# Reordering the gated first joints, the score chain and the kept keys, and multiplying the gated attention's value pieces as whole 32-bit numbers

### Which function is being tuned?

```python
h = rmsnorm(x, g_mix)                     # x: 1024 frames x 1024 channels
z = h @ W_in                              # q_a k_a v_a lr_a gate_a | q_b k_b v_b gate_b | m_a m_b
log_a = log_sigmoid(lr_a @ w_alpha + b_alpha) / 16
# A: gated linear attention in chunks of 64, b = cumulative log_a within the chunk, 4 heads of 128 keys, 256 values
qd, kd = q_a * exp(b), k_a * exp(-b);  qi, ki = q_a * exp(-b), k_a * exp(b)
attn = where(causal, qd @ kd.T, qi @ ki.T);  o_a = attn @ v_a + qd @ state
y_a = (rmsnorm(o_a) * silu(gate_a)) @ w_out_gla
# B: stick-breaking attention, 8 heads of 128, strictly causal
s = q_b @ k_b.T * 128 ** -0.5
w = exp(log_sigmoid(s) + sum over later keys before t of log_sigmoid(-s));  o_b = w @ v_b
y_b = (o_b * silu(gate_b)) @ w_out_sb
x = x + (sigmoid(m_a) * y_a + sigmoid(m_b) * y_b) @ w_out
x = x + sigmoid(rmsnorm(x, g_ple) @ W_pg) * (p @ W_pe)
out = rmsnorm(x, g_final)
```

### Which lines change?

Six things are done. The value pieces `wva` join those multiplied whole: no HIGH and LOW, and the weighed sums `ah` are kept once as 32-bit numbers with the channel's gain, by ACT alone, so one 32-bit product takes the place of three. The keys of the gated heads 2 and 3 go through half banks and are copied by ACT to two buffers (`kept`), from which DVE reads. The score products of the gated heads are made later and thinner between the pieces: head 0 in the keys of head 3, heads 1 and 2 in `qb`, the end of head 2 and head 3 in the first pieces of `ga`; they alternate between two PSUM areas. Six pieces of `ga` come ahead of all `wkt` pieces, and two behind them. In the score chain the ACT, DVE and PE lists are put in another order, with the turns of the blocks at other places. The first key piece is split in two steps.

```diff
-    EARLY_GATE = 3
-    GATE_AFTER = {1: [3], 3: [4], 5: [5], 7: [6, 7]}
-    stream_rows("ga", "w_in", GA, range(EARLY_GATE))
-    for h in range(SH):
-        stream_rows("wkt", "wk_t", 0, [h])
-        stream_rows("ga", "w_in", GA, GATE_AFTER.get(h, []))
+    GATE_AHEAD = 6
+    stream_rows("ga", "w_in", GA, range(GATE_AHEAD))
+    stream_rows("wkt", "wk_t", 0, range(SH))
+    stream_rows("ga", "w_in", GA, range(GATE_AHEAD, KD))
...
-    WHOLE = ("wkt", "wvb")
+    WHOLE = ("wkt", "wvb", "wva")
...
-            result(("scores", h), "A", 2)
+            result(("scores", h), "AB"[h % 2], 2)
...
@@ tensor: gated joints
             for k in range(KD):
-                if k == KD // 2:
-                    gate_logits(1)
                 mm = multiply("qa", k, hTo, [at("qa")[:, 0:QKW]], QKW)
             fills(mm, "qa")
+            gate_logits(1)
...
-                    if half == 1 and k >= 1:
-                        score_steps(0, 2 * (k - 1), 2 * k)
-            score_steps(0, 2 * (KD - 1), SCORE_STEPS)
...
-                    n = KD * half + k - 4
+                    n = KD * half + k - 1
                     if n >= 0:
-                        score_steps(1, 2 * n, 2 * n + 2)
+                        score_steps(0, n, n + 1)
 
             for i in range(KD):
                 half_piece("qb", i, hTo)
-                if i < 3:
-                    score_steps(2, 5 * i, 5 * i + 5)
-                if i >= 4:
-                    score_steps(3, 4 * (i - 4), 4 * (i - 4) + 4)
+                if i < 5:
+                    score_steps(1, 3 * i, 3 * i + 3)
+                else:
+                    score_steps(2, 3 * (i - 5), 3 * (i - 5) + 3)
...
-
-            for i in range(EARLY_GATE):
+            for i in range(GATE_AHEAD):
                 first_gate_piece(i)
-            is_taken(pe, ("qb", 1))
-            transpose_half("qbT", 1, qnb)
+                if i < 2:
+                    score_steps(2, 3 * i + 9, 3 * i + 12)
+                else:
+                    score_steps(3, 4 * (i - 2), 4 * (i - 2) + 4)
+                if i == 2:
+                    is_taken(pe, ("qb", 1))
+                    transpose_half("qbT", 1, qnb)
             for h in range(SH):
                 for k in range(KD):
                     key_query(h, k)
-                for i in GATE_AFTER.get(h, []):
-                    first_gate_piece(i)
+            for i in range(GATE_AHEAD, KD):
+                first_gate_piece(i)
...
@@ tensor: score chain
+            TURN_IN = {3: 0, 4: 1, 6: 2}
             for i, g in enumerate(GROUPS):
                 if i == NB - 2:
                     gate_pieces(GATES[0:1])
-                sb_scores(g, i - 3 if i >= 3 else None)
-            gate_pieces(GATES[1:2])
-            turn_weights(NB - 3)
-
+                sb_scores(g, TURN_IN.get(i))
+            turn_weights(3)
+            gate_pieces(GATES[1:3])
+            turn_weights(4)
...
             weigh_sb(0, "w1", 1)
-            turn_weights(NB - 2)
-            gate_pieces(GATES[2:3])
-            turn_weights(NB - 1)
+            turn_weights(5)
             gate_pieces(GATES[3:4])
+            turn_weights(6)
+            turn_weights(7)
+            pe.wait_ge(at_low, NB)
+            weigh_gla(0)
             is_taken(pe, ("w", 1, 0))
             is_taken(pe, ("w", 0, 0))
             weigh_sb(0, "w0", 0)
-            pe.wait_ge(at_low, NB)
-            weigh_gla(0)
...
@@ tensor: values
                 n = piece_of["wva", k]
-                is_split(n)
+                piece_in(pe, n)
                 is_taken(pe, ("ah", k))
                 for h in range(GH):
-                    for a, b in PASSES:
-                        mm = t.matmul(at("o_a")[:, h * DV:(h + 1) * DV], (ahl if a == LO else ahh)[k % 2][:, h, :],
-                                      weight(n, b, h * DV, DV), start=k == 0 and h % 2 == 0 and (a, b) == PASSES[0],
-                                      stop=k == KD - 1, skip_group_check=True)
+                    mm = t.matmul(at("o_a")[:, h * DV:(h + 1) * DV], ah[k % 2][:, h, :],
+                                  raw(n)[:, h * DV:(h + 1) * DV], start=k == 0 and h % 2 == 0,
+                                  stop=k == KD - 1, skip_group_check=True)
...
@@ scalar: kept keys, and the order of the gated joints
+            def keep_keys(h, half):
+                is_full(act, ("k", h, half))
+                frees(copy(kept[h - KEYS_KEPT][:, half * BANK:(half + 1) * BANK], at(("k", h, half))[:, :]),
+                      ("k", h, half))
+
+            high_parts("ka", 2)
             gate_logs(0)
-            high_parts("ka", 2)
-            gate_logs(1)
+            high_parts("ka", 3)
             is_full(act, "qa")
             is_taken(act, "rs_own")
             frees(copy(qna[:, :], at("qa")[:, 0:QKW], query_rs), "qa")
+            gate_logs(1)
             decays(0)
...
-            def high_gla(k):
+            def take_gla(k):
 
                 is_full(act, ("ah", k))
-                halves(copy(ahh[k % 2][:, :, :].rearrange("p h (g t) -> p h g t", t=OWN),
-                            at(("ah", k))[:, :].rearrange("p (g h t) -> p h g t", h=GH, t=OWN)), ("ah", k))
+                if k >= 2:
+                    is_used(act, piece_of["wva", k - 2])
+                frees(copy(ah[k % 2][:, :, :].rearrange("p h (g t) -> p h g t", t=OWN),
+                           at(("ah", k))[:, :].rearrange("p (g h t) -> p h g t", h=GH, t=OWN), gain[:, k:k + 1]),
+                      ("ah", k))
...
@@ vector: value pieces no longer split; heads 2 and 3 read the kept keys
-                if k:
-                    low_pieces("wva", k - 1)
...
-                is_halved(dve, ("ah", k))
-                by_head = "p h (g t) -> p h g t"
-                frees(rest(ahl[k % 2][:, :, :].rearrange(by_head, t=OWN),
-                           at(("ah", k))[:, :].rearrange("p (g h t) -> p h g t", h=GH, t=OWN),
-                           ahh[k % 2][:, :, :].rearrange(by_head, t=OWN)), ("ah", k))
...
+                if h >= KEYS_KEPT:
                     for half in range(2):
-                        is_full(dve, ("k", h, half))
-                        c = slice(half * BANK, (half + 1) * BANK)
-                        ins = v.tensor_tensor(enb[i][:, c], at(("k", h, half))[:, :], enb[i][:, c], ALU.mult)
-                    done_(ins)
+                        is_taken(dve, ("k", h, half))
+                    k_ = kept[h - KEYS_KEPT][:, :]
+                    done_(v.tensor_tensor(enb[i][:, :], k_, enb[i][:, :], ALU.mult))
+                    v.tensor_tensor(eb[i][:, :], k_, eb[i][:, :], ALU.mult)
```

More of the change, by code:

```diff
@@ L123, in weight_plan @@
     stream_halves("pg", "w_ple_gate")
-    return pieces, piece_of, HALF_ORDER, ends_of, GATES, gates_of, EARLY_GATE, GATE_AFTER, LATE_1, LATE_2
+    return pieces, piece_of, HALF_ORDER, ends_of, GATES, gates_of, GATE_AHEAD, LATE_1, LATE_2
 def by_partition(w):
@@ L170, in hybrid_block @@
     Q_SCALE = float(P) ** -0.5
-    pieces, piece_of, HALF_ORDER, ends_of, GATES, gates_of, EARLY_GATE, GATE_AFTER, LATE_1, \
+    pieces, piece_of, HALF_ORDER, ends_of, GATES, gates_of, GATE_AHEAD, LATE_1, \
         LATE_2 = weight_plan(D, QKW, RANK, GH, DV, PK)
@@ L182, in hybrid_block @@
                ("ple", 1): ("pe", 1)}
-    KEYS_IN_TURNS = 2
-    last_of.update({("ka", h): ("k", h) if h != KEYS_IN_TURNS else ("k", h, 1) for h in range(GH)})
+    KEYS_KEPT = 2
+    last_of.update({("ka", h): ("k", h) if h < KEYS_KEPT else ("k", h, 1) for h in range(GH)})
     last_of.update({("wkt", h): ("qp", h) for h in range(SH)})
@@ L282, in hybrid_block @@
     qna = place("qna", [P, QKW], R1 + 62)
-    qnb = place("qnb", [P, D], R1 + 24)
+    qnb = place("qnb", [P, D], R1 + 52)
+    kept = [place(f"kept{i}", [P, T], R1 + at_) for i, at_ in enumerate((52, 24))]
     AT = place("AT", [P, NB * (NB * GW + GW)], R2)
@@ L299, in hybrid_block @@
     wh = [place(f"wh{i}", [P, SH, P], R1 + 4 * i) for i in range(2)]
-    ahh = [place(f"ahh{i}", [P, GH, P], R1 + 8 + 2 * i, F32R) for i in range(2)]
-    ahl = [place(f"ahl{i}", [P, GH, P], R0 + at_, F32R) for i, at_ in enumerate((14, 37))]
+    ah = [place(f"ah{i}", [P, GH, P], R1 + 8 + 2 * i) for i in range(2)]
     ATh = place("ATh", [P, NB * NB * GW], R1 + 24, F32R)
@@ L374, in hybrid_block @@
         turn("qa")
-        turn(("k", KEYS_IN_TURNS, 0))
+        turn(("k", KEYS_KEPT, 0))
         turn("qaT")
-        result(("k", KEYS_IN_TURNS, 1), "T1")
+        result(("k", KEYS_KEPT, 1), "T1")
+        turn(("k", KEYS_KEPT + 1, 0))
+        turn(("k", KEYS_KEPT + 1, 1))
         for h in range(GH):
@@ L386, in hybrid_block @@
         for h in range(SH):
-            result(("qp", h), "BA"[h % 2], 1, 2)
+            result(("qp", h), "AB"[h % 2], 1, 2)
         for i, g in enumerate(GROUPS):
             result(("z", g), "AB"[i % 2])
[L390 to L395, removed]
+        for g in GROUPS:
+            if g == 2:
+                turn(("w1", 0))
```

(192 more changed lines are left out.)

80 lines of the change are left out of this document (23 added, 57 removed).

### Where does the old version spend its time?

One profiled execution on the slowest core, in us unless ns is written; L12 is line 12 of the kernel. 1 busy time (PEld: TensorE's weight loads), 2 busy tenths in 40 slices (PEclk: granted clock), 3 DMA queues, 4 the chain that ended last, 5 costly groups with the idle time before them and its releaser, 6 DMA issues.

```text
span 441.8 us, 6295 instructions; the slowest of 8 cores (425.6 to 441.8 us)
## 1 busy us (share of the span) xinstructions
PE 404.9 (92%) x2160; PEld 351.8 (80%) x2160; DVE 258.4 (58%) x319; ACT 230.1 (52%) x346; POOL 26.6 (6%) x18
## 2 busy tenths in 40 slices
PE   0999898999979999999899999999999998986982
PEld 0668677888969989999779989899999987864772
DVE  2893689687437605655666363504324169867974
ACT  2973785554345505567484272312324488546675
POOL 1020030000000010000101110201110000000000
PEclk9989996899988888898799898999999988889897
DMA  6991320003858820004113655822447789898601
GB/s 199 330 324 53 99 93 0 1 1 134 267 167 254 260 111 1 0 2 143 47 49 109 224 191 169 257 70 89 142 139 256 273 245 289 274 296 282 233 1 48
DMA packets 19273, 67.68 MB, mean 153 GB/s; under 512 B 2265, under 2 KB 2905, under 8 KB 19242
## 3 DMA queue, kind: packets, MB, share of 16 engines
q1 hardware_dynamic: 18810, 67.01, 46.8%
q10 hardware_dynamic: 432, 0.27, 0.2%
HBM read 66.74 MB, written 0.52 MB: 152 GB/s over the span
## 4 chain that ended last, share of the span: by engine, by line
PE 73%; ACT 10%; DVE 8%; issue 5%; DMA 2%; POOL 0%; ACTq 0%; DVEq 0%; SPq 0%; POOLq 0%
PE psT L989 11%; PE psC L697 7%; PE psT L1000 7%; PE psB L741 5%; PE psB L722 3%; PE psB L1010 3%; PE psA L741 3%; PE psC L922 3%; PE psA L959 3%; PE psA L1021 3%; PE psT L722 3%; PE psB L959 2%; DVE LOW L618 2%; PE psC L722 2%; PE psT L756 2%
## 5 line engine op out<-in xcount | busy, mean ns | idle before, releaser
L618 DVE TENSOR_TENSOR LOW<-RAW,HIGH 128x1024 fp32r<-128x1024 f32 x74 | 87.4, 1217 | 12.6 <-ACT HIGH L1107 12.3
L1107 ACT ACTIVATE HIGH<-RAW 128x1024 fp32r<-128x1024 f32 x74 | 74.5, 1054 | 4.0 <-DMA RAW<-in_tiles 3.7
L989 PE MATMUL psT<-WT,hnh 128*128 128x512 f32 (+1 forms) x192 | 50.5, 350 | 0.3 <-DVE WT L1488 0.3
L989 PEld LDWEIGHTS psT<-WT,hnh 128*128 128x128 f32 x192 | 34.4, 191 | 5.1 <-issue 0.5
L1488 DVE TENSOR_TENSOR ahl<-psT,ahh 128x512 fp32r<-128x512 f32 x8 | 5.5, 692 | 50.9 <-ACT ahh L1107 50.9
L989 PE MATMUL psT<-WT,hnl 128*128 128x512 f32 (+1 forms) x96 | 33.5, 349 | 0.0
L959 PE MATMUL psA<-HT,QP 128*128 128x512 f32 (+1 forms) x144 | 33.2, 389 | 0.0
L661 POOL TENSOR_TENSOR hnf<-hnf,small 128x1024 f32<-128x1024 f32 x8 | 17.6, 2197 | 251.4 <-DMA hnf<-in_x_slices 251.4
L697 PE MATMUL psC<-HIGH,hTo 128*128 128x512 f32 x96 | 30.6, 420 | 0.0
L959 PEld LDWEIGHTS psA<-HT,QP 128*128 128x128 f32 x144 | 27.1, 217 | 3.9
L959 PE MATMUL psB<-HT,QP 128*128 128x384 f32 (+2 forms) x144 | 28.2, 350 | 0.0
(11 more groups left out here) (230 smaller groups left out, 907.0 us busy)
## 6 DMA issues: line engine op xcount, KB each, us to landing
RAW<-in_tiles SPq DMA_DIRECT2D x106, 512.0 KB, 5.5
xin<-in_x_t SPq DMA_DIRECT2D x8, 512.0 KB, 11.8
hnf<-in_x_slices SPq DMA_DIRECT2D x8, 512.0 KB, 4.9
xo<-in_x_own_t SPq DMA_DIRECT2D x1, 512.0 KB, 16.6
ggla<-in_g_gla_out SPq DMA_DIRECT2D x1, 512.0 KB, 3.7
xo<-in_x_own SPq DMA_DIRECT2D x1, 512.0 KB, 5.5
gfin<-in_g_final SPq DMA_DIRECT2D x1, 512.0 KB, 7.2
out_rows<-res SPq DMA_DIRECT2D x1, 320.0 KB, 2.2
```

The source lines that it names most:

```text
L618: ins_of(LOW[raw_slot[n]][:, :], raw(n)[:, :], HIGH[high_slot[n]][:, :].bitcast(F32), ALU.subtract).then_inc(w_low, 1)
L989: mm = t.matmul(at((name, k))[:, (g - 4 * half) * P:BANK], h_, WT[:, g:4 * half + 4, j, b, :], start=j == 0 and (a, b) == PASSES[0], stop= ...
L1107: return s.activation(out_, in_, ACT.Copy, scale=scale)
```

### How fast was the old version?

| | before |
|---|---|
| median of 3 runs | 439.51 us (438.63 to 439.77) |
| profiled execution, its own time | 443.3 us |
| its span, slowest core | 441.8 us |
| spans of the 8 cores | 425.6 to 441.8 us |
| mean granted TensorE clock of the slowest core | 0.904 |
| busy: PE, DVE, ACT | 404.9, 258.4, 230.1 us |
| chain that ended last: PE, ACT, DVE | 73%, 10%, 8% |

### Did it help?

New time over old: 0.9716, so faster.

The kernel after took 427.67 us (median) against 439.56 us before; the ratio is 0.9716, 95% interval 0.9645 to 0.9787. The ratio goes by fast executions alone, since in some executions of any kernel the cores of a die run at a lower clock (one of the four of the kernel after took 457.59 us so). On another chip, with the kernel before at 434.87 us, the ratio was 0.9708.

A forecast was written before the change was run, and what follows sets the result against it. TensorE was taken to bound the kernel wherever the change acts. 439.5 - 7.9 (waits) + 2.1 (values) - 2.5 (clock) + 2 (new waits) = 433.2 us; predicted 433.5 us, range 428 to 439.

The forecast's parts named there:

- four waits: At first gate piece, second head's gate logits, a score-chain PSUM turn and first score product: up to 7.9 us saved.
- new ones: New TensorE waits elsewhere, at the kept keys or in the retimed score chain: 2 us added.
- The clock: Stretch of 13 us at granted clock 0.61, 5.1 us shorter at full clock; half of it, 2.5 us, saved.
- thin products: Low clock stood where thin score products lay between keys; thinner mixing and no wait ahead may bring 2.5 us.
- The score chain: A wait of 2.0 us for a PSUM turn goes, as other TensorE work stands in front of it.
- The values: Whole product about 1.78 us against 1.52 us split: 0.26 us more in each of 8 slices, 2.1 us.
- The relief of ACT and DVE: Split work taken from ACT and DVE at the values gives nothing back, since TensorE was busy for all 105 us.
- The other side: Another 13 us at 0.61 over query and gate pieces, moved waits back: about 442 us; chance of slower 0.10.

The follow-up runs named there:

- the control: The kernel after, unchanged, run again on the third chip against the kernel before there: 421.38 us, ratio 0.9708.

### Why the prediction had the direction right and the size wrong

**The main cause.** TensorE stood still for 2.1, 1.6 and 2.6 us at three places of the gated attention's part: ahead of the second head's gate logits, ahead of the first score product and at the first gate piece. Behind such stalls the chip granted it 1.2 GHz instead of 2.4 GHz for a while, on most cores: behind the second for some 10 us on seven of eight cores of the kernel before. Reordering those joints took away the stalls and the slow stretches behind them. With the joints alone put back as before the kernel took 0.9971 of the time before, where the full change takes 0.9708 (on another chip): 2.6 of the 2.9%, some 11 us. In the mean of the eight cores 9.2 us of it lie ahead of the first score product of the stick-breaking attention, 4.9 of them lost to the lower clock and 4.3 to waits and order. Within one execution of that kernel two cores escaped the lower clock or nearly, and took 421.5 and 422.5 us; two that had most of it took 431.6 and 432.2 us, with the same program.

**The waits.** The prediction took 7.9 us for four waits and 2 us for new ones. The four did go. But the core that was read had a low clock for long and so shorter waits: on another core of the same execution the same four sum to 11.3 us, and after the change the slowest core waits 6.7 us in the same part, of which 6.4 us are at places that had none. The net, 4.6 us, is close to the 5.9 us taken, but by luck: both terms were too small, and their errors nearly cancelled. One wait was put at nothing: the first key piece, now split in two steps, had held TensorE for 2.3 us on one core and not at all on the core that was read. With the old joints the second half of that piece began 1.6 us later in the mean of the cores.

**The clock: the step that failed.** The prediction saw the stretch of 13 us at a granted clock of 0.61, put its cost at 5.1 us, named thin products first and the wait ahead of them second as its cause, and gave the change half of it, 2.5 us. The stretch went entirely: the granted clock over the same 13 us is 1.00 after. It was also not alone. On core 0 before, the clock was 0.83 over 50 to 60 us and again over 121 to 131 us, behind the stalls for the logits and for the first gate piece, 1.7 us each. Together 8.5 us, against 1.7 us at one place in that part on the slowest core after, plus 1.7 us early in the input. By this the term should have been 7 us or so, which is most of the miss of 6 us on the cores that set the time; with the joints put back it was 4.9 us in the mean of the cores. The weight given to thin products was wrong as well. With the thin products set thicker but no wait before them the kernel before became 0.9% faster and the stretch left seven of eight cores; with a single stall of 2.1 us put into the kernel after, seven of eight cores fell to 1.2 GHz behind it (a granted clock of 0.66 over 5 us on the core looked at), and the way to the first product of the stick-breaking queries grew by 4.1 us. One core in the first of these runs fell without a stall directly ahead, so thin products may add to it; no run separates that.

**The score chain.** The prediction counted one wait of 2.0 us. With the old chain put back, TensorE waited 6.5 us there instead of 3.0, and from the first score product to the first value product it took 90.2 us instead of 86.4, on every core whatever its clock. That is 3.8 us. The core whose wait was read had a granted clock of 0.90 in that part and waited 2.0 us; another core of the same execution, at 0.95, waited 5.0 us at the same line, and one at 0.99 waited 6.2 us.

**The values.** The step was right and its size near, in part by luck. The forecast was 0.26 us more in each of 8 slices, 2.1 us, from 1.78 us for another whole product less 1.52 us for the split one. At full clock they measured 1.73 and 1.43 us: 0.30 us a slice and 2.4 us in all (110.7 against 108.3 us from the first value product to the last). The 1.52 us had been read partly at a lower clock. The relief of ACT and DVE was worth nothing in this stage, as forecast. What was not foreseen is that the 2.4 us do not reach the end: with the pieces split the kernel took 1.9 us more behind the values, 1.7 of them lost to the lower clock, and 0.5 us more in the score chain. The total is 0.9697 of the time before with the values split, 0.9708 with them whole.

**The other side.** The prediction feared 13 us more at 0.61 once the thin score products were drawn out. In the 40 core traces that have the new joints, none shows such a long stretch there. Short ones remain, at the late query tiles for instance.

**The sum.** By parts: 7.9 us of waits less 2 of new ones, found 4.3 us in the joints and 3.8 in the chain; 2.5 us of clock, found 4.9 us in the mean of the cores and 8 to 9 us on those that set the time; 2.1 us lost at the values, found 2.4 and given back elsewhere. The found parts overlap and add to more than the 12 us measured: undone one by one they give 3.4% against 2.9%. The direction was right, the clock term was too small by a factor of two in the mean and of three or more on the cores that set the time, and the measured 427.67 us lay just under the range of 428 to 439 us.

The Trainium skill, in "TensorE: Matmul & The Clock Gate", section "What's actually happening", says that the gate follows TensorE's recent activity and is free-running, so that where it changes varies from run to run. The traces agree, from core to core: in the kernel before one core of eight with the same stalls kept 1.00 where the others had 0.61 or 0.62.

### What carries over to other kernels?

Price a TensorE stall by the granted clock behind it, not by its own length alone: 2.1 us of standing still cost 4 us here, and behind one of 1.6 us ahead of thin products 5 to 7 us were lost to the clock. Compare the cores of one execution before pricing a term: the fastest core of the kernel before (425.6 against 441.8 us, the stretches at 0.81 included) showed without any experiment that the clock was worth more than the 5.1 us of one stretch. Waits should be read on a core whose clock is high in that part, as a slow TensorE hides them.

### What did the runs show of the hardware?

The same stall does not cost the same on every core: with the old joints two cores showed no lower clock in that part and two others three stretches of it each, within one execution; 421.5 and 432.2 us were the ends.

A third level of the granted clock, 0.81, stood beside full and half on the first chip, at nearly the same times on two or on all four cores of a die (in the kernel before on cores 0 and 1, 2 and 3, 4 and 5, 6 and 7 in pairs). The profiles on the second chip show none of it, and the control on the third shows it on two cores alone, late in the kernel. It may be why the kernel before took 439.6 us on the first and 435.2 and 434.9 us on the others; the gain does not need it, since the ratio was 0.9716 on the first and 0.9708 on the third. The Trainium skill, in "TensorE: Matmul & The Clock Gate", section "Seeing it yourself", tells of a limiter of peak current that takes a whole die to 13/16 of the clock when three or more of its cores run dense matmuls; the level agrees with the rows, the whole die only in part: in the kernel after cores 0 to 3 had it together, but in the control two cores of the die had it and two did not. No run here tests the current.

A whole 32-bit product of 256 columns took 216 ns a record in two records (1.73 us in 8), so 432 ns, against 3 times 119 ns (1.43 us in 12) for its three fp32r products at full clock: a fifth more TensorE time for the work of two splits saved.
